# Expert results as 64 rows of 4 KB instead of 128 half rows of 2 KB, with the gathered tokens in the upper 64 partitions

## The edit

- `x` and `y` become two halves of one tile `rows` of 128 partitions and 2 x 1024 numbers: `y` the partitions 0 to 63 with whole rows of 1024, `x` the partitions 64 to 127. `to` and the copy into it shrink to 64 partitions.
- ScalarE's copy out of PSUM becomes two instructions of 64 x 512: the left half from PSUM partitions 0 to 63 and the right half from 64 to 127, both into partitions 0 to 63.
- The scatter sends 64 rows of 4 KB in place of 128 half rows of 2 KB, and `y_rows` is laid out by whole rows. The read back is one contiguous 512 KB for each of the 8 transfers.
- The transposes of `x` take the lower right quarter of the identity as their moving operand.
- `x` is cleared by VectorE in one instruction ahead of its first wait, not by GpSimd in two; GpSimd's two clears of `y` are 64 x 1024 each. The column `half` is gone, and `place` adds a constant in its stead.

```diff
--- before.py
+++ after.py
@@ -2555,7 +2555,8 @@
         expert = sb("expert", [1, NB], I32)
         pairs = sb("pairs", [1, 1], I32)
         idx, place = sb("idx", [ER, NB + 2], U32), sb("place", [P, NB], U32)
-        x, y, to = sb("x", [ER, 2, D]), sb("y", [P, 2, HID]), sb("to", [P, 2], U32)
+        rows, to = sb("rows", [P, 2, D]), sb("to", [ER, 2], U32)
+        y, x = rows[0:ER], rows[ER:]
         xT = sb("xT", [P, 2, KD * ER])
         K.y_stored = [nc.alloc_semaphore(f"y_stored{layer}_{s}") for s in range(2)]
         K.x_gathered = [nc.alloc_semaphore(f"x_gathered{layer}_{s}") for s in range(2)]
@@ -2586,7 +2587,7 @@
         over = sb("over", [P, NE, MORE])
         cmpb, fexp, npairs = sb("cmpb", [1, NOV, NE]), sb("fexp", [1, NOV]), sb("npairs", [1, 1])
         destf, dest = sb("destf", [P, 2, TT]), sb("dest", [P, 2, TT], U32)
-        beyond, half = sb("beyond", [P, 1]), sb("half", [P, 1])
+        beyond = sb("beyond", [P, 1])
         absent = sb("absent", [P, NB])
         row, block_of = sb("row", [P, 2, TT], U32), sb("block", [P, 2, TT], U32)
         row_oh, block_oh = sb("row_oh", [P, 2, TT, 2 * ER]), sb("block_oh", [P, 2, TT, NB])
@@ -2616,7 +2617,6 @@
             @block.gpsimd
             def _(pool):
                 for s in range(2):
-                    nc.gpsimd.memset(x[:, s, :], 0.0)
                     nc.gpsimd.memset(y[:, s, :], 0.0).then_inc(cleared, 1)
                 nc.gpsimd.memset(to[:, :], ABSENT).then_inc(cleared, 1)
                 nc.gpsimd.memset(before[:, :], 1.0).then_inc(made, 1)
@@ -2705,8 +2705,7 @@
                     done(nc.vector.tensor_reduce(col(index), scratch, AX, ALU.min))
                     done(nc.vector.tensor_tensor(out, wide(index, n), iota[:, 0:n].unsqueeze(1).broadcast_to(shape), ALU.is_equal))
 
-                nc.vector.memset(half[0:ER, :], -1.0)
-                done(nc.vector.memset(half[ER:, :], 2.0 * S - 1.0))
+                nc.vector.memset(x[:, :, :], 0.0)
                 dve.wait_ge(logits, 1)
                 dve.wait_ge(made, 10)
                 done(nc.vector.tensor_copy(lg[:, :, :], K.bank[3][:, 0:TT * NL].rearrange("p (t n) -> p t n", t=TT)))
@@ -2784,8 +2783,9 @@
                 done(nc.vector.tensor_scalar(pairs[:, :], npairs[:, :], float(NE // 2), None, ALU.add))
                 done(nc.vector.memset(idx[:, NB:NB + 2], ABSENT))
                 dve.wait_ge(listed, 1)
-                done(nc.vector.tensor_scalar(absent[:, :], K.bank[2][:, 0:NB], 0.5, beyond[:, :], ALU.is_lt, ALU.mult))
-                done(nc.vector.scalar_tensor_tensor(out=place[:, :], in0=K.bank[2][:, 0:NB], scalar=half[:, :], in1=absent[:, :], op0=ALU.add, op1=ALU.add))
+                listing = K.bank[2][:, 0:NB]
+                done(nc.vector.tensor_scalar(absent[:, :], listing, 0.5, beyond[:, :], ALU.is_lt, ALU.mult))
+                done(nc.vector.scalar_tensor_tensor(out=place[:, :], in0=listing, scalar=-1.0, in1=absent[:, :], op0=ALU.add, op1=ALU.add))
                 done(nc.vector.tensor_scalar(idx[:, 0:NB], place[0:ER, :], ABSENT + S - 1, None, ALU.bitwise_and))
 
 
@@ -2799,7 +2799,7 @@
 def store_rows(nc, K, y, to, s):
 
     nc.gpsimd.indirect_dma_start(out=K.y_rows, out_offset=bass.IndirectOffsetOnAxis(ap=to[:, s:s + 1], axis=0),
-                                 in_=y[:, s, :], in_offset=None, bounds_check=4 * S - 1, oob_is_err=False).then_inc(K.y_stored[s], 16)
+                                 in_=y[:, s, :], in_offset=None, bounds_check=2 * S - 1, oob_is_err=False).then_inc(K.y_stored[s], 16)
 
 
 def moe_experts(nc, K, A, layer, expert, pairs, idx, place, raw, x, y, to, xT, weight, picked, tail):
@@ -2856,11 +2856,9 @@
                 for s in range(2):
                     sp.wait_ge(y_stored[s], n * 16 + 16)
                 sp.sem_inc(asked, 1)
-                rows = K.y_rows.rearrange("(h q) c -> q h c", h=2)
                 for t in range(TT):
                     for k in range(2):
-                        sp.dma_start(picked[:, k, t, :].rearrange("p (h c) -> p h c", h=2),
-                                     rows[k * S + t * P:k * S + (t + 1) * P]).then_inc(K.picked[2 * t + k], 16)
+                        sp.dma_start(picked[:, k, t, :], K.y_rows[k * S + t * P:k * S + (t + 1) * P, :]).then_inc(K.picked[2 * t + k], 16)
                 if K.opening:
                     K.opening.begin(sp)
                 if tail.dst is None:
@@ -2883,7 +2881,7 @@
                 def scatter(s, b):
 
                     pool.wait_ge(y_kept, b + 3)
-                    nc.gpsimd.tensor_copy(to[:, s:s + 1], place[:, ds(b, 1)]).then_inc(directed, 1)
+                    nc.gpsimd.tensor_copy(to[:, s:s + 1], place[0:ER, ds(b, 1)]).then_inc(directed, 1)
                     pool.wait_ge(directed, b + 1)
                     pool.sem_inc(asked, 1)
                     store_rows(nc, K, y, to, s)
@@ -2912,7 +2910,7 @@
                     pe.wait_ge(x_loaded[s], i * 16)
                     pe.sem_inc(asked, 1)
                     for k in range(KD):
-                        last = nc.tensor.transpose(TX[:, k * ER:(k + 1) * ER], x[:, s, k:D:KD], K.ident[0:ER, 0:ER])
+                        last = nc.tensor.transpose(TX[:, k * ER:(k + 1) * ER], x[:, s, k:D:KD], K.ident[ER:, ER:])
                     last.then_inc(x_turned, 1)
 
                 def gate_up(s, i, slot, loaded):
@@ -2987,7 +2985,8 @@
                 def store(s, i, b):
                     act.wait_ge(down_ready, b + 1)
                     act.wait_ge(y_stored[s], i * 16 + 16)
-                    nc.scalar.activation(y[:, s, :], DB[s][:, :], ACT.Copy).then_inc(y_kept, 1)
+                    nc.scalar.activation(y[:, s, 0:HID], DB[s][left, :], ACT.Copy)
+                    nc.scalar.activation(y[:, s, HID:], DB[s][right, :], ACT.Copy).then_inc(y_kept, 1)
 
                 make_gate(0, 0)
                 keep_h(0, 0)
@@ -3332,7 +3331,7 @@
     K.wide_bank = K.banks[:, 4 * S:6 * S]
     K.x = nc.alloc_sbuf_tensor("x_tok", [P, TT, D], F32)
     constants(nc, K)
-    K.y_rows = nc.dram_tensor("y_rows", (2 * 2 * S, HID), F32, kind="Internal").ap()
+    K.y_rows = nc.dram_tensor("y_rows", (2 * S, D), F32, kind="Internal").ap()
     raw = nc.alloc_sbuf_tensor("raw", [P, 2 * KD * CW], F32)
     K.raw = raw
     K.raw_columns = raw[:, :].rearrange("p (s k c) -> p s k c", s=2, k=KD)
```

## The program it belongs to

```python
def expert_block(args):
    xb, e = args
    h = jax.nn.silu(xb @ w_gate[e]) * (xb @ w_up[e])
    return h @ w_down[e]
...
y_rows = lax.map(expert_block, (x_rows, block_e)).reshape(n_rows, d)
y = jax.ops.segment_sum(y_rows * row_gate[:, None], row_tok, num_segments=t + 1)[:t]
```

## The kernel as it stood

| what | us |
| --- | --- |
| median of 3 runs | 3347.22 |
| the profiled execution, its own time | 3341.96 |
| its span, first to last instruction | 3340.1 |
| first layer's experts and routing, about | 1858 to 2425 |
| second layer's, about | 2764 to 3340 |
| TensorE busy | 2960.0 (89%) |
| ScalarE busy | 845.8 (25%) |
| GpSimd busy | 467.3 (14%) |

### Profiler output for the unedited kernel

How to read it: one execution, slowest core, us unless ns; L and a number is a source line. 1 busy time by engine, 2 the same in 40 slices (tenths; PEclk the granted TensorE clock), 3 DMA queues, 4 the chain that set the end, 5 groups by cost and what they waited for, 6 DMA issues and landing times. The chain is left out here.

```text
span 3340.1 us, 39097 instructions
## 1 busy us (share of the span) xinstructions
PE 2960.0 (89%) x14879; PEld 2068.4 (62%) x14879; DVE 1155.5 (35%) x1831; ACT 845.8 (25%) x1687; POOL 467.3 (14%) x662
## 2 busy tenths in 40 slices
PE   7998989899989999999899898888689888978885
PEld 6787767788768878787678533333278665333332
DVE  3553754323353333437464400000263463000002
ACT  2514851332223320114560111111111341111111
POOL 0131520000000000000260111111122321111110
PEclk9998999999989999999899898889789998999887
DMA  4242022134323333222005599999733136999996
GB/s 129 88 106 77 2 64 89 39 88 101 93 82 102 91 91 101 88 88 76 3 20 172 233 408 411 392 408 405 291 112 109 37 113 272 409 406 397 396 403 250
DMA packets 239027, 604.60 MB, mean 181 GB/s; under 512 B 39646, under 2 KB 181340, under 8 KB 214204
## 3 DMA queue, kind: packets, MB, share of 16 engines
q1 hardware_dynamic: 227004, 583.05, 47.6%
q0 software_dynamic: 10560, 16.27, 1.4%
q10 hardware_dynamic: 1344, 3.67, 0.5%
HBM read 595.56 MB, written 24.16 MB: 186 GB/s over the span
## 5 line engine op out<-in xcount | busy, mean ns | idle before, releaser
L2924 PE MATMUL bank<-slot,moe_xT 128*64 128x512 f32 x1856 | 488.6, 686 | 139.1 <-DMA slot<-in_moe_w_up 133.1
L2924 PEld LDWEIGHTS bank<-slot,moe_xT 128*64 128x64 f32 x1856 | 167.2, 157 | 419.0 <-issue 407.5
L3018 DVE TENSOR_TENSOR ex_h<-ex_gate,bank 64x512 f32<-64x512 f32 x64 | 44.2, 690 | 919.4 <-ACT ex_gate L2981 919.4
L263 PE MATMUL bank<-hT_hi,cut_lo 128*128 128x512 f32 x1248 | 308.2, 389 | 0.0
L263 PE MATMUL bank<-hT_hi,ahead 128*128 128x512 f32 x624 | 253.4, 406 | 28.0 <-DVEq L471 17.9
L263 PEld LDWEIGHTS bank<-hT_hi,cut_lo 128*128 128x128 f32 x1248 | 234.3, 188 | 48.7
L263 PE MATMUL bank<-hT_lo,ahead 128*128 128x512 f32 x624 | 251.1, 402 | 0.0
L263 PE MATMUL bank<-hT_hi,cut_hi 128*128 128x512 f32 x624 | 243.3, 390 | 1.3 <-DVE cut_hi L292 1.3
L263 PE MATMUL bank<-hT_lo,cut_hi 128*128 128x512 f32 x624 | 242.8, 389 | 0.0
L2941 PE MATMUL bank<-slot,ex_hT 128*64 128x512 f32 x960 | 217.4, 592 | 2.3 <-ACT ex_hT L2985 2.3
L2981 ACT ACTIVATE ex_gate<-bank 64x512 f32<-64x512 f32 x64 | 37.7, 590 | 611.4 <-PE bank L2924 611.4
(11 more groups left out here) (576 smaller groups left out, 5170.1 us busy)
## 6 DMA issues: line engine op xcount, KB each, us to landing
slot<-in_moe_w_gate SPq DMA_DIRECT2D x60, 2048.0 KB, 14.1
slot<-in_moe_w_up SPq DMA_DIRECT2D x60, 2048.0 KB, 18.6
slot<-in_moe_w_down SPq DMA_DIRECT2D x60, 2048.0 KB, 10.4
raw<-in_w_in SPq DMA_DIRECT2D x26, 1024.0 KB, 5.4
raw<-in_w_ffn_in SPq DMA_DIRECT2D x44, 512.0 KB, 5.0
raw<-in_ssd_w_in SPq DMA_DIRECT2D x20, 1024.0 KB, 5.3
raw<-in_attn_w_qkv SPq DMA_DIRECT2D x18, 1024.0 KB, 5.0
raw<-in_w_in SPq DMA_DIRECT2D x24, 512.0 KB, 4.3
```

What stands on the lines that cost most here:

```text
L263: last = nc.tensor.matmul(out, a(pa, k), b(pb, k), start=(begins and late == "hi" and k == 0 and n == 0), stop=(ends and late == "lo" and ...
L2924: last = nc.tensor.matmul(GU[s][rows, :], xT[:, s, k * ER:(k + 1) * ER], raw[slot][which][:, k * HID:(k + 1) * HID], start=(k == 0), stop= ...
L3018: nc.vector.tensor_tensor(h[:, s, :], gate[:, s, :], GU[s][right, :], ALU.mult).then_inc(h_ready, 1)
```

## Measured

The edit hardly moved the run time (+0.36%).

The change makes the kernel a little slower: 3357.84 us in the median (3350.99 to 3374.04, 11 runs) against 3344.38 for the kernel before in the same session. The ratio is 1.0036, 95% interval [1.002, 1.0053], some 12 us. "No change" is outside the interval, and the bound of 0.3% is inside it. The range held the time; the forecast of nothing at all did not. It was luck that the range held: the time lies outside the 3341 to 3355 that the forecast gave for its own case, and inside only because the range reached to 3378 for the slower rival, which did not come (see "Every scatter sent twice").

The account below looks back on a forecast made before the run. Weight loads filling the DMA engines in the expert stage were taken as the bound. Terms 0.96 + 0.06 - 0.08 - 0.4 = +0.5 us gave 3347.7 us against the median 3347.22; range 3337 to 3378.

Parts of the forecast that it names:

- the bound of 0.3%: Whole kernel: runs lie within 11 us, so about 0.3% (10 us) can be told from no change.
- the forecast of nothing at all: Whole kernel: no change, +0.5 us, 3347.7 against the median; its own range 3341 to 3355; chance 0.63.
- the slower rival: Expert stage: a scatter reading 64 partitions slows loads as the gather's write does; +30 us, 3377; slower given 0.25.
- The scatter itself: Scatter in each block: packets already 4 KB, so no gain; 0 taken, with ends 0 and +30 us.
- The gather moves to the upper half; same rows, same bytes: 0: Gather of tokens, now into partitions 64 to 127: no cost or gain, 0.
- The faster rival: Expert stage: writing 64 to 127 while reading 0 to 63 stops the gather hindering loads; -29 us, 3319; chance 0.12.
- In the loop: nothing: Two copies for one in the expert loop: scatter and next gather leave 0.48 us later, covered; 0 taken.
- the 3.3 us of cover: Expert loop: gathered tokens land at 3014.1 and TensorE turns them at 3017.44, so a later gather was taken as hidden.
- The bound of +4.8: Expert loop: if ten token waits grew by 0.48 us each and none were absorbed, +4.8 us.
- Layers' ends: Two copies for one at the layers' ends: last copy +0.48 us twice, +0.96; the copy before it +0.06.
- The read back: Read back at each layer's end: the first transfer comes sooner, 0.2 us a layer, -0.4 us.
- Routing and GpSimd's preparation: Routing: moved clears hidden while VectorE idles, nothing. Scatter preparation 1.022 to 0.98 us, on the path at two ends, -0.08.

Follow-up runs that it names:

- Every scatter sent twice: Kernel before and changed kernel, each with a second copy of every scatter into a spare array: ratios 1.0103 and 1.0146 to the kernel before.
- delay, tokens lower: Half rows: kernel before with its copy out of PSUM cut into two on ScalarE, 1.0025. Whole rows: changed kernel with its halves swapped, 1.0016.
- no delay, tokens upper: Half rows: kernel before with gathered tokens moved to partitions 64 to 127, 1.0017. Whole rows: changed kernel with VectorE copying the right half, 1.003.
- the split copy: Kernel before with only the copy out of PSUM cut into two 64x512 copies on ScalarE: ratio 1.0025.
- whole rows alone: Changed kernel with halves swapped (tokens in partitions 0 to 63) and the right half copied by VectorE: ratio 1.0009, 3346.88 us.
- the run with the gather first: Kernel before with GpSimd issuing each gather ahead of the scatter of the block before it: ratio 0.9988.

## Review

### Why the prediction was right and wrong

All the one-part kernels side by side, ratio to the kernel before:

| | half rows | whole rows |
| --- | --- | --- |
| no delay, tokens lower | 1 (run again 0.9994) | 1.0009 |
| delay, tokens lower | 1.0025 | 1.0016 |
| no delay, tokens upper | 1.0017 | 1.003 |
| delay, tokens upper | | 1.0036 (the change) |

Upper half: +0.0017, +0.0021, +0.0020 in the three pairs that differ by it (half rows without delay, whole rows without, whole rows with), about 6 us. Delay: +0.0025, +0.0007, +0.0006, mean 0.0013, about 4 us. Whole rows: +0.0009, -0.0009, +0.0013, mean 0.0004, not told from nothing. Together 0.0036, as they must be: steps that lead from before to the change add up to it. Each single difference is no surer than 0.001 to 0.002. Three pairs that agree, two of them between kernels that are both edited, and the loads' rate and time carry the upper half. The delay rests mostly on the split copy; its other two differences are within the noise.

- **The scatter itself: 0, right.** The packets stayed 4 KB and 80 to a transfer, whole rows alone cost nothing measurable, and the second scatter cost 34 us from 128 partitions and 31 to 37 from 64. The time moved the slower rival's way, but not by its mechanism: its sign, a scatter's stretch near 354 GB/s, did not come. The rule of the Trainium skill, "SBUF — State Buffer", "Door 1: The DMA port swizzle", which as an estimate gave +12 us here (from one block's 0.08 MB; from the mean of 16.27 / 132 = 0.12 MB it would be +18), does not show in the scatter's read: whole rows alone cost 3 us by the ratio, and at most 7.
- **"The gather moves to the upper half; same rows, same bytes: 0": wrong,** the largest miss, about 6 us. Same bytes do not mean the same hindrance: loads beside the gather ran at about 362 GB/s in place of 371. The faster rival expected a gain from the same move; it came out as a loss, and its sign, a gather's stretch near 439 GB/s, did not come (365 in the change). What is shown is that the loss goes with the tokens' place; why the upper half is dearer is open.
- **"In the loop: nothing": wrong,** about 4 us in the mean of the three differences, 8 in the clearest. The second copy takes 0.60, not 0.48; the copy of turned tokens came 0.28 later, not at its old time; and the 3.3 us of cover were those of one round, while 10 gathers were already late before the change. The bound of +4.8, ten waits that grow and are not absorbed, was near the right size. As an estimate, the split copy's 9.6 us more of waits at a third (4 of 12 us, by the run with the gather first) are 3 us; the later copy of the turned tokens adds up to 18 x 0.28 = 5 us, since 64 - 46 = 18 blocks of the change wait for no load. The two were not measured apart, and one profile's waits are a weak base for either.
- **Layers' ends: mechanism right, size off.** The last copy is now two of 0.59 and 0.60 in the chain: +0.6 a layer for +0.48.
- **The read back: wrong sign in this profile, too small to matter.** The first sum starts 3345.64 - 3341.95 = 3.69 us after the issue began, not 3.2; issuing took 4.12 for 4.23.

```profile
3336.89 0.59 ACT moe_rows L2988
3337.49 0.60 ACT moe_rows L2989
...
3341.95 3.58 DMA picked<-y_rows
...
3345.64 1.29 DVE x_tok L2825
```

- **Routing and GpSimd's preparation: right.** The scatter's preparation fell from 1.022 to 0.918 us, 0.10 us where the sum took 0.04 at each layer's end: too little to matter.

```profile
L2801 POOL DMA_INDIRECT y_rows<-moe_rows,moe_to x68 | 62.4, 918 | 55.8 <-POOL moe_to L2884 53.1 <-PE bank L2913 1.7 <-issue 1.0
```

Of the signs that the prediction listed, most could not tell: two copies 0.60 us apart and 80 packets per transfer came as said, but so they would with or without a loss. From 2950 to 3000 us the loads ran at 397 GB/s, under the 400 to 408 that it called right; with whole rows alone, which lose nothing measurable, it was 395.

Open: why partitions 64 to 127 are dearer for the gather than 0 to 63, whether whole rows cost a small part (up to 0.0022 by the interval), and how much of the 4 us of delay comes from late gathers.

### What to carry to other kernels

Where loads fill the DMA engines, the partitions that a small transfer writes counted here for more than the size of its rows: try spreading it over all 128. A cover read from one round is not the cover of the loop; rows that already show waits of that kind say that some rounds have none. And an order in which the fetch for a later block goes ahead of the store of an earlier one is cheap to try: here it removed nearly every token wait, though little time.

### What the runs showed of the hardware

With the tokens in the upper half, TensorE runs the transposes of `x` (rows 64 to 127) and of `h` (rows 0 to 63) at the same time. Its timeline in the kernel with the tokens alone in the upper half:

```profile
2867.88 0.76 PE L2915 MATMUL bank<-ident,moe_x 64*128 64x64 f32 x5
2868.38 0.33 PE L2932 MATMUL bank<-ident,ex_h 64*128 64x64 f32 x1
2868.48 0.27 PE L2915 MATMUL bank<-ident,moe_x 64*128 64x64 f32 x1
2868.55 0.28 PE L2932 MATMUL bank<-ident,ex_h 64*128 64x64 f32 x1
...
2869.66 0.65 PE L2924 MATMUL bank<-third,moe_xT 128*64 128x512 f32 x2 [0.59 <-ACT moe_xT L2977]
```

The same round of the kernel before:

```profile
2864.11 1.09 PE L2915 MATMUL bank<-ident,moe_x 64*128 64x64 f32 x8
2865.04 0.64 PE L2932 MATMUL bank<-ident,ex_h 64*128 64x64 f32 x4
2865.89 4.51 PE L2924 MATMUL bank<-third,moe_xT 128*64 128x512 f32 x20 [0.20 <-ACT moe_xT L2977]
```

The Trainium skill, "TensorE: Matmul & The Clock Gate", section "Part 3: Packing small matmuls — row/col tiling", states that products in distinct row groups run side by side; the trace agrees. It gains nothing in this round: from the first transpose to the next product it is 1.78 us both times, because ScalarE's copy of the tokens is waited for in either case. In such a round the longer wait for that copy (7.9 us against 2.2 in the span) is time that stood before as transposes, not a loss.

Two copies of 64 x 512 in a row on ScalarE cost 0.60 us each, start to start, where two of 128 x 512 within one group took 1.08 together. And 50 us of TensorE work in unchanged code can run at a granted clock of 0.67 in one execution and 1.00 in another, which moved everything behind it by 19 us; the later stage had to be compared by its own start.
